# Cached keys of the second head group read by quarter rows and turned on VectorE; the other key tiles copied by ScalarE and VectorE in turn

### What does this kernel compute?

```python
def band_attention_sample(q, k_all, v_all, n_past, dil, band, slopes):
    t = q.shape[1]
    j = jnp.arange(band + 1)
    idx = n_past + jnp.arange(t)[:, None] - j[None, :] * dil
    valid = idx >= 0
    idx = jnp.maximum(idx, 0)
    kg = k_all[:, idx].astype(jnp.float32)
    vg = v_all[:, idx].astype(jnp.float32)
    sc = jnp.einsum('bthd,btjhd->bhtj', q.astype(jnp.float32), kg) * (HEAD_DIM ** -0.5)
    sc = sc - slopes.astype(jnp.float32)[:, None, None] * (j * dil).astype(jnp.float32)
    sc = jnp.where(valid, sc, NEG_INF)
    lse = jax.nn.logsumexp(sc, axis=-1)
    p = jnp.exp(sc - lse[..., None])
    o = jnp.einsum('bhtj,btjhd->bthd', p, vg)
    return o, lse.transpose(0, 2, 1)
```

### What was edited?

The key chunks are taken in another order: group 0, then the second and third group by turns (`KEY_TYPES`). The chunks of the second group (8 per layer) are loaded in four pieces with the columns of each 128-column block on 32 partitions, so that a descriptor reads 512 bytes of a row where it read 2048; VectorE turns the whole 128 x 2048 chunk with its 32 x 32 transpose into `keysT`, and TensorE uses it from there. Their queries (`q_one`) are placed by 32-row pieces, half by ScalarE and half by VectorE. The tiles of the other 10 chunks go through TensorE as before; even ones are copied by ScalarE, odd ones by VectorE. The steps are laid out over 18 half units and one last step (`KEY_STEPS`), from the second half unit on. The first gate chunk is loaded before the last two key chunks and split into its parts ahead of the last step. The samples' softmax of the first half follows all key copies.

```diff
+GATE_AHEAD = 16
 
 
 def chunk_kinds():
 
     steps = ["W" if kind == "G" else "C" for kind, _ in V_LOADS]
-    return ["W"] * N_IN + ["C"] * (N_CACHE // 2) + steps + ["W"] * (KT + N_DENSE)
+    keys = ["C"] * (N_CACHE // 2)
+    keys.insert(GATE_AHEAD, steps[0])
+    return ["W"] * N_IN + keys + steps[1:] + ["W"] * (KT + N_DENSE)
...
+KEY_TYPES = [(0, None)] + [(g, t) for t in range(DS) for g in (1, 2)]
+
+
+def by_quarters(n):
+
+    return KEY_TYPES[n][0] == 1
+
+
 def cache_tiles():
 
-    out = [(0, b, 0, b, None) for b in range(BH)]
-    for g in (1, 2):
-        for t in range(DS):
-            out += [(1 + DS * (g - 1) + t, b, g, b, t) for b in range(BH)]
-    return out
+    return [(n, b, g, b, t) for n, (g, t) in enumerate(KEY_TYPES) for b in range(BH)]
...
-def copied_by_act(m):
-
-    left = HB * NT - m
-    return left in (8, 7, 6, 5, 4, 2) or left > 11 and m % 2 == 0
-
-FIRST_STEP = 2
-
-
-def step_tiles(v, part):
-    at = BH * (v - FIRST_STEP) + 2 * part
-    return [m for m in (at, at + 1) if 0 <= m < NT]
-
-
-REST = step_tiles(NU, 1)[-1] + 1
+KEY_SLOTS = 2 * (NU + 1)
+KEYS_FROM = 3
+ROWS_AT = 4
+QUARTERS_AT = (1, (KEYS_FROM + NQ - 2) // 2)
+
+
+def key_steps():
+
+    out = [[] for _ in range(KEY_SLOTS + 1)]
+    for q in range(HB * NQ):
+        half, n = divmod(q, NQ)
+        at = KEYS_FROM + q
+        out[min(at, KEY_SLOTS)].append(("score", half, n))
+        for b in range(BH if not by_quarters(n) else 0):
+            out[min(at - 2 + b // 2, KEY_SLOTS)].append(("turn", half, BH * n + b))
+    for steps in out[:KEY_SLOTS]:
+        steps.sort()
+    last = out[KEY_SLOTS]
+    score = [x for x in last if x[0] == "score"]
+    turn = [x for x in last if x[0] == "turn"]
+    assert len(score) == 3 and len(turn) == BH
+    out[KEY_SLOTS] = [score[0], turn[0], turn[1], score[1], turn[2], turn[3], score[2]]
+    return out
+
+
+KEY_STEPS = key_steps()
+TURNED_AHEAD = [[NQ * half + n for kind, half, n in KEY_STEPS[at + 1] if kind == "score" and by_quarters(n)]
+                for at in range(KEY_SLOTS)]
...
+        keysT = [[view(ws_at + 2 * CH * free_half[L] + CH * i, BH, 4, 4, QUAD) for i in range(2)] for L in range(LAYERS)]
...
+        def place_queries(e, L, half):
+
+            rows = q_all.rearrange("p (g j) b t h -> p g j (b t) h", g=G)
+            for he in range(2):
+                p = slice(64 * he, 64 * he + 64)
+                for j in range(J):
+                    e.tensor_copy(rows[p, :, j, :, 2 * j + he], new_queries(half)[p, :, j, :]).then_inc(rows_placed.sem, 1)
+                e.wait_ge(rows_placed.sem, rows_placed.at(L, 16 * half + 4 * he + 4))
+
+        def place_far(e, L, half):
+
+            for he in range(2):
+                p = slice(64 * he, 64 * he + 64)
+                one = view(q_one_at + J * BH * DS * 32, J * BH * DS * 32)[p, :]
+                for j in range(J):
+                    e.tensor_copy(strided(one, j * BH * DS * 32 + 2 * j + he, (128, BH), (32 + H, DS)),
+                                  new_queries(half)[p, 2, j, :].rearrange("p (b t) -> p b t", b=BH)).then_inc(rows_placed.sem, 1)
+                e.wait_ge(rows_placed.sem, rows_placed.at(L, 16 * half + 4 * he + 12))
+
+        def wait_quarters(e, L, half):
+
+            if half == 0:
+                e.wait_ge(zeroed.sem, zeroed.at(L, 1))
+            else:
+                e.wait_ge(scored.sem, scored.at(L, NQ - 1))
+
+        def place_quarters(copy, half, he):
+
             for j in range(J):
-                h = 2 * j + he
-                src = qT.rearrange("p (g j) t -> p g j t", g=G)[p, :, j, at:at + 16]
-                e.tensor_copy(q_all.rearrange("p (g j) b t h -> p g j (b t) h", g=G)[p, :, j, :, h], src)\
-                    .then_inc(filled.sem, 1)
-                one = view(q_one_at, 2 * J * BH * DS * 32)[p, :]
-                e.tensor_copy(strided(one, j * BH * DS * 32 + h, (J * BH * DS * 32, 2), (128, BH), (32 + H, DS)),
-                              src[:, 1:G].rearrange("p g (b t) -> p g b t", b=BH)).then_inc(filled.sem, 1)
+                one = view(q_one_at, J * BH * DS * 32)[QUAD * j:QUAD * (j + 1), :]
+                for x in (2 * he, 2 * he + 1):
+                    copy(strided(one, x * BH * DS * 32 + 2 * j + he, (128, BH), (32 + H, DS)),
+                         new_queries(half)[QUAD * x:QUAD * (x + 1), 1, j, :].rearrange("p (b t) -> p b t", b=BH))\
+                        .then_inc(quarters_placed.sem, 1)
...
+                    if c in QUARTERED:
+                        dst = view(slot(c), BH, 4, 128)
+                        src = src.rearrange("(k s) b (i d) -> i s b k d", k=4, i=4)
+                        send(L, c, [(dst[QUAD * i:QUAD * (i + 1)], src[i]) for i in range(4)])
+                    else:
+                        send(L, c, [(view(slot(c), BH, 512), src)])
...
+                    quarters = by_quarters(q % NQ)
+                    if quarters:
+                        e.wait_ge(quarters_placed.sem, quarters_placed.at(L, 16 * (half + 1)))
+                        e.wait_ge(keys_turned.sem, keys_turned.at(L, half * DS + (q % NQ + 1) // 2))
+                    else:
+                        if n0:
+                            e.wait_ge(rows_placed.sem, rows_placed.at(L, 16 * (half + 1)))
+                        for n in range(n0, n0 + BH):
+                            S.wait_read(e, ("kT", half, n))
                     for j in range(J):
                         for n in range(n0, n0 + BH):
                             _, _, g, b, t = TILES[n]
@@ -1200,8 +1273,9 @@
                                 inc = full[S.bank(job)] if n == NT - 1 else scored.sem
                             qs = (q_all[:, j, b].rearrange("p t h -> p (t h)") if g == 0
                                   else q_one[:, 4 * (g - 1) + j, DS * b + t, :])
-                            mm(S.ps(job)[32 * b:32 * b + 32, 160 * g:160 * g + 128], qs,
-                               cacheT[L][(BH * q + b) % CACHE_SLOTS][:, j, :], False, (n0 + BH, j) == (NT, J - 1), inc, mixed=True)
+                            keys = keysT[L][q % 2][:, b, :, j, :] if quarters else cacheT[L][(BH * q + b) % CACHE_SLOTS][:, j, :]
+                            mm(S.ps(job)[32 * b:32 * b + 32, 160 * g:160 * g + 128], qs, keys, False,
+                               (n0 + BH, j) == (NT, J - 1), inc, mixed=True)
...
-                LAG = 2
-
-                def cache_step(m):
-                    if m < HB * NT:
-                        turn_cache(m // NT, m % NT)
-                    if m in (LAG, NT + LAG + BH - 1):
-                        score_new(m // NT)
-                    if m >= LAG and (m - LAG) % BH == BH - 1:
-                        score_chunk((m - LAG) // BH)
-                    if m == NT + PT_AT:
-                        turn_s_probs(0)
-
+                def key_steps_at(at):
+                    for kind, half, n in KEY_STEPS[at]:
+                        if kind == "turn":
+                            turn_cache(half, n)
+                            continue
+                        if n == 0:
+                            score_new(half)
+                        if (half, n) == (1, NQ - 1):
+                            turn_s_probs(0)
+                        score_chunk(half * NQ + n)
 
                 for v in range(NU + 1):
                     if v + 1 < NU:
                         scores(v + 1)
-                    for m in step_tiles(v, 0):
-                        cache_step(m)
+                    key_steps_at(2 * v)
                     if v == 1:
                         S.wait_read(e, ("vt", 2, 2))
                     if v >= 1:
                         values(v - 1)
-                    for m in step_tiles(v, 1):
-                        cache_step(m)
+                    key_steps_at(2 * v + 1)
                     if v < NU:
                         turn_probs(v)
-                for m in range(REST, HB * NT + LAG):
-                    cache_step(m)
+                key_steps_at(KEY_SLOTS)
...
+                def cache_copies(at):
+
+                    for kind, half, n in KEY_STEPS[at]:
+                        if kind == "turn" and n % 2 == 0:
+                            m = half * NT + n
+                            wait_cache_slot(e, L, S, m)
+                            copy(S, ("kT", half, n), cacheT[L][m % CACHE_SLOTS],
+                                 S.ps(("kT", half, n)).rearrange("p (j m) -> p j m", j=J))
...
+                    if v in QUARTERS_AT:
+                        half = QUARTERS_AT.index(v)
+                        wait_quarters(e, L, half)
+                        place_quarters(lambda out, in_: e.activation(out, in_, ACT.Copy), half, 0)
...
-                for m in range(REST, HB * NT):
-                    cache_copy(m)
-                    if m == NT + EXP_AT:
-                        sample_exp(e, L, 0)
-                    if m == NT + PT_AT + 2:
-                        place_probs(e, L, S, 0)
```

(136 more changed lines are left out.)

### What did one profiled run look like?

The page is one execution under the profiler, slowest core; times in us unless marked ns, Lnnn a source line. Parts: engine busy times, 40 slices in busy tenths (PEclk is TensorE's granted clock), DMA queues, the critical chain, the costliest instruction groups (busy, mean ns, idle before and its releaser), DMA issues.

```text
span 1913.6 us, 44783 instructions
## 1 busy us (share of the span) xinstructions
PE 1877.8 (98%) x20479; PEld 1282.5 (67%) x20480; DVE 638.8 (33%) x1081; ACT 460.9 (24%) x688; POOL 193.3 (10%) x260
## 2 busy tenths in 40 slices
PE   8999999999999999999999999999999999999998
PEld 8998877999999998877874353534435353443535
DVE  5456543654434556643541010110201011020101
ACT  5434442444424444443431000000000000000000
POOL 2114100233403113200100000000000000000000
PEclk9999999999999999999999999999999999999999
DMA  9443799655545443689547999999999999999996
GB/s 300 144 154 123 234 310 358 202 160 159 172 158 185 152 144 130 211 287 356 187 160 265 415 383 409 404 383 409 373 415 386 404 407 382 410 375 415 385 405 267
DMA packets 212399, 553.82 MB, mean 289 GB/s; under 512 B 11482, under 2 KB 107914, under 8 KB 195680
## 3 DMA queue, kind: packets, MB, share of 16 engines
q1 hardware_dynamic: 208864, 541.71, 76.7%
q0 software_dynamic: 3248, 9.18, 1.4%
q10 hardware_dynamic: 96, 0.02, 0.0%
HBM read 543.46 MB, written 7.77 MB: 288 GB/s over the span
## 4 chain that ended last, share of the span: by engine, by line
PE 95%; DVE 2%; DMA 1%; ACT 1%; issue 1%; SPq 0%; DVEq 0%; POOL 0%; ACTq 0%; POOLq 0%
PE psum L952 89%; PE psum L960 6%; DMA low_part<-in_w_branch_attn 1%; DVE w_split L1823 1%; ACT w_split L1544 0%; DMA low_part<-in_x_sample 0%; DVE low_part L2322 0%; DVE low_part L1816 0%; DVE low_part L1935 0%; DVE high_part L1940 0%; ACT low_part L1514 0%; DVE high_part L1860 0%; DVE xn_split L1835 0%; SPq L814 0%; DVE xn_tok L2186 0%
## 5 line engine op out<-in xcount | busy, mean ns | idle before, releaser
L952 PE MATMUL psum<-low_part 128*32 128x512 f32 (+3 forms) x6926 | 675.2, 526 | 6.8 <-ACT low_part L1514 4.8
L952 PEld LDWEIGHTS psum<-xn_split,w_split 128*128 128x128 f32 x3744 | 502.8, 188 | 36.7 <-issue 31.0
L952 PE MATMUL psum<-xn_split,w_split 128*128 128x288 f32 x3744 | 519.4, 297 | 1.5 <-DVE w_split L1823 1.3
L952 PEld LDWEIGHTS psum<-low_part 128*32 128x32 f32 (+2 forms) x6926 | 239.9, 114 | 398.0 <-issue 390.1
L952 PE MATMUL psum<-low_part,high_part 128*32 128x256 f32 (+3 forms) x6636 | 343.3, 359 | 3.4 <-DVE low_part L1816 2.3
L1823 DVE TENSOR_TENSOR w_split<-low_part,w_split 128x2048 fp32r<-128x2048 f32 x104 | 238.7, 2296 | 267.0 <-ACT w_split L1544 266.8
L952 PEld LDWEIGHTS psum<-low_part,high_part 128*32 128x32 f32 (+1 forms) x6636 | 217.0, 111 | 129.2 <-issue 14.9
L1544 ACT ACTIVATE w_split<-low_part 128x2048 fp32r<-128x2048 f32 x104 | 199.1, 1914 | 264.8 <-PE psum L952 216.7
L2334 DVE TENSOR_TENSOR low_part<-high_part,psum 128x384 f32<-128x384 f32 (+1 forms) x48 | 29.8, 621 | 426.2 <-PE psum L952 423.8
L1787 ACT ACTIVATE high_part<-psum 128x384 f32<-128x384 f32 (+1 forms) x48 | 25.9, 544 | 395.0 <-PE psum L952 394.1
L960 PE MATMUL psum<-high_part,low_part 128*128 128x128 f32 (+2 forms) x839 | 109.8, 281 | 10.1 <-DMA low_part<-in_x_sample 6.9
(11 more groups left out here) (159 smaller groups left out, 942.7 us busy)
## 6 DMA issues: line engine op xcount, KB each, us to landing
low_part<-in_we_down SPq DMA_DIRECT2D x112, 1024.0 KB, 8.5
low_part<-in_cache_kv_g SPq DMA_DIRECT2D x72, 1024.0 KB, 5.7
low_part<-in_we_gate SPq DMA_DIRECT2D x64, 1024.0 KB, 8.2
low_part<-in_we_up SPq DMA_DIRECT2D x64, 1024.0 KB, 8.6
low_part<-in_w_in SPq DMA_DIRECT2D x55, 1024.0 KB, 5.1
low_part<-in_we_gate SPq DMA_DIRECT2D x64, 768.0 KB, 7.7
low_part<-in_we_up SPq DMA_DIRECT2D x64, 768.0 KB, 7.3
low_part<-in_w_dense SPq DMA_DIRECT2D x33, 1024.0 KB, 5.4
```

Of the source, the lines that this page charges most:

```text
L952: signal(e.matmul(out, lhsT, rhs, start=start, stop=stop, skip_group_check=mixed), inc)
```

### How long did it take before?

| what | before |
| --- | --- |
| median of three runs | 1919.84 us |
| the profiled execution, and its span | 1915.48 us, 1913.6 us |
| mean granted TensorE clock | 0.996 |
| busy: TensorE, VectorE, ScalarE, GpSimd | 1877.8, 638.8, 460.9, 193.3 us |
| chain that ended last, by engine | TensorE 95%, VectorE 2%, DMA 1%, ScalarE 1%, issue 1% |
| loads of cache chunks: number, size, median from issue to landing | 72, 1024 KB, 5.7 us |

### Did it help?

New time over old: 1.0204, so slower.

The changed kernel takes 1958.3 us in the median (four runs, 1955.67 to 1962.57), where the kernel before took 1919.34 (four runs): a ratio of 1.0204, 95% interval 1.0181 to 1.0226. It is 39 us slower.

What follows compares the result with a forecast made beforehand. The prediction took TensorE to set the pace where the change acts: 31.5 us of transposes removed in both layers, less about 8 us of waits, gives 24 us saved, so 1896 us, range 1882 to 1912.

Steps and rivals of the forecast that it cites:

- TensorE sets the pace, and the change takes 31.5 us of transposes off its path: Key chunks, both layers: eight chunks' transposes per layer leave TensorE, about 15.8 us per layer, all on the path; scores stay.
- A turn of 2048 columns takes about 2.3 us on VectorE: VectorE, eight key chunks per layer: about 2.3 us per turn, estimated by slope from transposes of 384 and 512 columns.
- Waits take back about 4 us per layer: Attention units: softmaxes behind turns, query placing in 32-row pieces and the samples' later first softmax cost about 4 us per layer.
- VectorE's busy time per unit: Attention units: VectorE busy about 4 us of 6; with a turn over 6 us, against about 7 us of TensorE, fitting narrowly.
- At most small waits for loads: Key loads, eight chunks in 512-byte pieces: demand starts earlier and is spread, so at most small waits.
- The forecast way to the other side, loads at half rate: 512-byte loads: each of 16 takes 3 us longer, two thirds of 48 us show as waits, about 1928 us; no separate chance.

### Why was the prediction wrong?

The main cause of the measured outcome is where the change puts the key steps. It moves all 18 key chunks of a layer among the prompt's attention units, and there each step stands right behind the copy, turn or query placing that feeds it. In the key stage of the first layer TensorE was idle for 28.6 us instead of 5.5, and its mean granted clock was 0.88 instead of 0.98; the stage took 20.9 us longer, the second layer's 20.0, together 40.9 of the 47.2 us by which the profiled spans differ. Two runs show the cause from both sides. The new layout with every chunk still transposed by TensorE took 2004.8 us, 88 us over the kernel before. The changed kernel with all its work and only the order of some steps and query placements moved took 1926.6 us, which gives back 31.7 us; 9.8 us over the kernel before (1916.8 beside that run) stay.

Point by point:

- **TensorE sets the pace, and the change takes 31.5 us of transposes off its path.** The direction held: 128 fewer transposes a layer are recorded. In the new layout the turns on VectorE save 46.5 us (2004.8 against 1958.3), more than the transposes alone. With them go waits for tile copies: 25.0 us a layer in the layout without turns (15.9 + 7.8 + 1.3), 8.4 in the changed kernel (6.0 + 0.9 + 0.9 + 0.6).
- **A turn of 2048 columns takes about 2.3 us on VectorE.** It takes 2.30.
- **Waits take back about 4 us per layer.** This is the step that failed. TensorE's idle time grew by 23.1 us in the first layer's stage (28.6 - 5.5). The listed waits are 9.4 us a layer behind the turns, 6.0 behind ScalarE's copies, 4.2 behind the samples' softmax, and 6.2 behind the placing of queries. I counted VectorE's busy time per unit and found that it fits; what counted was the order: the scores of a turned chunk came 1.2 to 2.5 us before its turn was done, in six of eight chunks. I also read over the single PSUM bank that the change gives to the second half's tile transposes among the units, where the part behind the units had four. With seven of eight turns cut to a quarter of their columns the kernel took 1938.5 us: the turns' length is about half of the loss, not all.
- **The clock was put at nothing: it was no term of my sum.** The whole span had a mean granted clock of 0.980 after 0.996. At two levels, 1.2 and 2.4 GHz, that is 78 us at the lower one (2 x 0.020 x 1960.8) instead of 15. Where TensorE is busy, half of that time is lost, so up to about 32 us of the difference is work at half speed. The stage gives an estimate: the removed transposes should have cut TensorE's busy time by 15.2 us a layer (8 x 1.90), and it fell by 2.2, so about 13 us a layer went to the lower clock, if the rest of the work is taken as equal. The stage's 20.9 us are then 23.1 of idle time and 13 of slower work, less the 15.2 taken away. The reordered kernel did nearly the same work in that stage in 7.4 us less busy time, at a clock of 0.95, and with 12.0 us less idle time. What makes the clock fall is not shown: with the gaps filled by narrow idle matmuls TensorE was idle for only 3.5 us of the stage, and the clock was still 0.91.
- **At most small waits for loads.** This held for the change as made: no load stands among TensorE's waits, and with the chunks loaded in whole rows the kernel took 1957.6 us. The forecast way to the other side, loads at half rate, was not the way it went. It is close, though: with the second half's keys put behind the units, on four banks, TensorE waited 11.8 us of one layer for loads, and the kernel took 1931.2 us.

What stays open: none of the runs brought the turns below the kernel before. The best, the one with some steps reordered, ends its first key stage 1.5 us later than before, and reaches the branch projections behind the value chunks 5.4 us later (341.2 against 335.8 us); between the two its clock was 0.96, where it had been 1.00. From 305 to 315 us it was 0.84 with TensorE busy for all 10 us. Why it falls there was not found.

### What carries over to other kernels?

Work taken from a busy engine pays only if the steps left on it still have something to do while their feeders run: for each moved step, write down what stands between the producer and the consumer on the consumer's engine, and how many buffers the moved work gets, before summing busy times. When an engine near 100% busy starts to have short gaps, look at its granted clock before pricing them. Test a rearrangement without its new trick, and the trick in another order: the two together told here that the trick paid in the new places and that the places did not.

### What did the runs show of the hardware?

- Loads in 512-byte pieces, on 32 partitions each, use the DMA engines less well than whole 2048-byte rows. With both kinds mixed, 252 GB/s went with a busy share of 1.08 (the kernel with some steps reordered, 190 to 222 us) and 237 GB/s with 0.95 (the one with the second half's keys behind the units, 222 to 260 us). In the latter, the value chunks and gate weights alone reached 335 GB/s at 0.97. With the same chunks in the same places, from 160 to 275.2 us, the changed kernel moved 179 GB/s at a share of 0.66, and with whole rows 190 GB/s at 0.58. The Trainium skill, "DMA: Bandwidth & Descriptors", section Specifications, gives 512 bytes as the smallest transfer at line rate. These rows do not agree, though the pieces differ from the rows in their partitions too.
- TensorE's clock fell to half in stretches without idle time: behind 3.76 us of 32-column matmuls, 32 score matmuls took 1.89 us instead of 1.08. Behind 3.66 us of the same matmuls, a few us earlier, it did not fall. The kernel before already had a clock of 0.93 from 176 to 200 us, with TensorE busy for all 24. The Trainium skill, "TensorE: Matmul & The Clock Gate", section "Part 1: The HAM clock gate", says that the clock is set by how busy the engine has been recently. By that a fall without idle time is not excluded, and these rows show some.
- A 32-column fp32 matmul with 128 x 128 weights took 244 ns (9 in 2.20 us) in the fills of the gaps at full clock. The trace records it as two instructions, 122 ns each; a tile transpose with 128 columns took 123 ns (16 in 1.97 us). So its small width did not make it short.
